# Dilated and memory attention in units of three head pairs, with keys regrouped and weighted sums a unit behind

## What was changed

Inside `attend_window` alone. The scores of a whole unit (six matmuls, or four for the memory branch) are issued in one batch, into PSUM tiles that hold two pairs in one bank. The weighted sums run one unit behind the transposes. The rings of the exponentials (S) and of the copied transposes (PT) go from four and two to six pairs. GpSimd copies the keys into a contiguous, regrouped array for dilation 4 and one for dilation 16 (eight pieces each, after the stores of units 4 to 19), and the dilated score matmuls read them from there; the queries, which are the weights of those matmuls, are still read at steps. To make room, the values of dilation 16 use the array of dilation 1, and are loaded after unit 31. The key loads are split at rows 256, 1024, 2048 and 3072 instead of every 1,024, and the two constants load after the first group. Cut to its core:

```diff
     units += [Unit("C", 0, 0, t) for t in range(NT)]
-    items = [(u, i) for u, U in enumerate(units) for i in range(U.pairs)]
     upto = [0]
     for U in units:
         upto.append(upto[-1] + U.pairs)
-    NI, NU = len(items), len(units)
-    GROUPS = NT // 8
+    NI, NU = upto[-1], len(units)
+    STARTS = (0, 256, 1024, 2048, 3072, SEQ)
+    GROUPS = len(STARTS) - 1
+    PIECES = 8
     FILL = 12
+    RING = 6
+
+    def group_of(t):
+        return max(g for g in range(GROUPS) if STARTS[g] <= t * P)
+
     with ExitStack() as ctx:
         def sb(name, shape, dt=F32):
             return ctx.enter_context(nc.sbuf_tensor("w_" + name, shape, dt))
...
-        akT, aq, cq = sb("akT", [P, SEQ]), sb("aq", [P, 3, SEQ]), sb("cq", [P, 2, SEQ])
-        v = [sb(f"v{d}", [P, NT, P]) for d in DILATIONS]
+        aq, cq = sb("aq", [P, 3, SEQ]), sb("cq", [P, 2, SEQ])
+        keys = [sb(f"keys{d}", [P, SEQ]) for d in DILATIONS]
+        v = [sb(f"v{d}", [P, NT, P]) for d in DILATIONS[:2]]
+        v.append(v[0])
         ckT, cv = sb("ckT", [P, 2, MEM]), sb("cv", [P, 2, MEM])
         ident, band, none = sb("ident", [P, P]), sb("band", [P, 2 * P]), sb("none", [P, 2 * P])
-        S = sb("S", [P, 4, 2, 2 * P])
-        PT = sb("PT", [P, 2, 4, P])
+        S = sb("S", [P, RING, 2, 2 * P])
+        PT = sb("PT", [P, RING, 4, P])
         o = sb("o", [P, 3, PW])
         linv = sb("linv", [P, 2, 4])
-        SC = [[ctx.enter_context(nc.psum_tensor(f"w_SC{a}{s}", [P, 2 * P], F32)) for s in range(2)]
+        SC = [[ctx.enter_context(nc.psum_tensor(f"w_SC{a}{s}", [P, 2, 2 * P], F32)) for s in range(2)]
               for a in range(2)]
         TP = [ctx.enter_context(nc.psum_tensor(f"w_TP{i}", [P, 4, P], F32)) for i in range(2)]
         OP = [ctx.enter_context(nc.psum_tensor(f"w_OP{i}", [P, 8, HD], F32)) for i in range(2)]
...
+        def score(i, s):
+
+            return SC[i // 2][s][:, i % 2, :]
+
+        def scored(u, i):
+
+            return 2 * (upto[u] + (i + 1 if i == 2 else 2))
...
             for g in range(GROUPS):
-                rows = slice(1024 * g, 1024 * (g + 1))
+                rows = slice(STARTS[g], STARTS[g + 1])
...
-                sp.dma_start(across(akT[:, rows]), turned(T_AK)).then_inc(keys_in[g], 16)
+                sp.dma_start(across(keys[0][:, rows]), turned(T_AK)).then_inc(keys_in[g], 16)
                 for i in range(3):
                     sp.dma_start(across(aq[:, i, rows]), turned(T_AQ + i)).then_inc(keys_in[g], 16)
-                sp.dma_start(v[0][:, 8 * g:8 * g + 8, :], scr["akv"][rows, P:2 * P].rearrange("(t p) c -> p t c", p=P))\
-                    .then_inc(keys_in[g], 16)
-            for which in (1, 2):
+                sp.dma_start(v[0][:, STARTS[g] // P:STARTS[g + 1] // P, :],
+                             scr["akv"][rows, P:2 * P].rearrange("(t p) c -> p t c", p=P)).then_inc(keys_in[g], 16)
+                if g == 0:
+                    sp.dma_start(ident[:, :], ins["ident"]).then_inc(const_in, 16)
+                    sp.dma_start(band[:, :], ins["band"]).then_inc(const_in, 16)
+
+            def dilated_values(which):
                 d = DILATIONS[which]
                 view = scr["akv"][:, P:2 * P].rearrange("(n p r) c -> r p n c", p=P, r=d)
                 for r in range(d):
                     nb = NT // d
                     sp.dma_start(v[which][:, r * nb:(r + 1) * nb, :], view[r, :, :, :]).then_inc(v_in[which], 16)
+
+            dilated_values(1)
...
+            sp.wait_ge(pv_done, upto[NT])
+            dilated_values(2)
...
+            def gather(which, piece):
+
+                d, n = DILATIONS[which], SEQ // PIECES
+                if which == 1 and piece == 0:
+                    for g in range(GROUPS):
+                        pool.wait_ge(keys_in[g], 80)
+                m = SEQ // d
+                if n <= m:
+                    r, at = piece * n // m, piece * n % m
+                    src = keys[0][:, r + d * at:r + d * (at + n - 1) + 1:d]
+                    pool.tensor_copy(keys[which][:, piece * n:(piece + 1) * n], src).then_inc(gathered, 1)
+                else:
+                    k = n // m
+                    src = keys[0][:, :].rearrange("p (m r) -> p r m", r=d)[:, piece * k:(piece + 1) * k, :]
+                    dst = keys[which][:, piece * n:(piece + 1) * n].rearrange("p (r m) -> p r m", r=k)
+                    pool.tensor_copy(dst, src).then_inc(gathered, 1)
+
...
                 else:
                     pool.dma_start(scr["o"][U.n * P:(U.n + 1) * P, 768:1024], o[:, u % 3, 0:4 * HD])\
                         .then_inc(stored[u % 3], 16)
+                if 4 <= u < 4 + 2 * PIECES:
+                    gather(1 + (u - 4) // PIECES, (u - 4) % PIECES)
             for i in range(3):
...
-            def loads(u, i):
+            def loads(u):
                 U = units[u]
-                if i:
-                    return
                 if U.kind == "C":
                     pe.wait_ge(c_in, 64)
                 elif U.which == 0:
-                    pe.wait_ge(keys_in[U.n // 8], 80)
+                    pe.wait_ge(keys_in[group_of(U.n)], 80)
                 else:
                     pe.wait_ge(v_in[U.which], 16 * DILATIONS[U.which])
-
-            def scores(k):
-                u, i = items[k]
+                    pe.wait_ge(gathered, PIECES * U.which)
+
+            def scores(u):
                 U = units[u]
-                loads(u, i)
-                if k >= 2:
-                    pe.wait_ge(s_biased, 2 * (k - 1))
-                for s in range(2):
-                    half = slice(HD * s, HD * s + HD)
-                    if U.kind == "C":
-                        query = cq[half, i, U.n * P:(U.n + 1) * P]
-                        key = ckT[half, i, :]
-                    else:
-                        d = DILATIONS[U.which]
-                        q0, q1 = U.r + d * P * U.n, U.r + d * (P * (U.n + 1) - 1) + 1
-                        query = aq[half, i, q0:q1:d]
-                        key = akT[half, q0 - d * P * (len(U.blocks) - 1):q1:d]
-                    pe.matmul(bank(k, s)[:, P * U.blocks[0]:2 * P], query, key, start=True, stop=True)\
-                        .then_inc(s_ready, 1)
-
...
-            def turn(k):
-                u, i = items[k]
-                U = units[u]
+                loads(u)
+                for i in range(U.pairs):
+                    if u and i != 1:
+                        pe.wait_ge(s_biased, 2 * min(upto[u], upto[u - 1] + (2 if i == 0 else 3)))
+                    for s in range(2):
+                        half = slice(HD * s, HD * s + HD)
+                        if U.kind == "C":
+                            query = cq[half, i, U.n * P:(U.n + 1) * P]
+                            key = ckT[half, i, :]
+                        else:
+                            d = DILATIONS[U.which]
+                            q0 = U.r + d * P * U.n
+                            k1 = U.r * (SEQ // d) + P * (U.n + 1)
+                            query = aq[half, i, q0:q0 + d * (P - 1) + 1:d]
+                            key = keys[U.which][half, k1 - P * len(U.blocks):k1]
+                        pe.matmul(score(i, s)[:, P * U.blocks[0]:2 * P], query, key, start=True, stop=True)\
+                            .then_inc(s_ready, 1)
+
+            def turn(u, i):
+                k = upto[u] + i
                 pe.wait_ge(exp_done, 2 * (k + 1))
                 if k >= 2:
                     pe.wait_ge(pT_ready, k - 1)
-                for b in U.blocks:
+                for b in units[u].blocks:
                     for s in range(2):
-                        mm = pe.transpose(TP[k % 2][:, 2 * b + s, :], S[:, k % 4, s, b * P:(b + 1) * P], ident[:, :])
+                        mm = pe.transpose(TP[k % 2][:, 2 * b + s, :], S[:, k % RING, s, b * P:(b + 1) * P], ident[:, :])
                 mm.then_inc(p_turned, 1)
 
-            def values(k):
-                u, i = items[k]
-                U = units[u]
+            def values(u, i):
+                U, k = units[u], upto[u] + i
                 pe.wait_ge(pT_ready, k + 1)
                 if i == 0 and u >= 2:
                     pe.wait_ge(o_out, u - 1)
...
                             h = i + 3 * s
                             nb = NT // DILATIONS[U.which]
                             val = v[U.which][:, U.r * nb + U.n + b - 1, s * HD:(s + 1) * HD]
-                        mm = pe.matmul(OP[u % 2][:, h, :], PT[:, k % 2, 2 * b + s, :], val,
+                        mm = pe.matmul(OP[u % 2][:, h, :], PT[:, k % RING, 2 * b + s, :], val,
                                        start=(b == U.blocks[0]), stop=(b == 1))
                 mm.then_inc(pv_done, 1)
 
-            def fill(k):
-
-                if k >= 2:
-                    pe.wait_ge(pT_ready, k - 1)
+            def fill():
+
                 for _ in range(FILL):
```

(116 more changed lines are left out.)

## The program it belongs to

```python
BATCH, SEQ, HEAD_DIM, MEM_LEN = 1, 4096, 64, 256
A_HEADS, A_KV_HEADS, C_HEADS = 6, 2, 4
DILATED_PATTERNS = ((128, 1), (512, 4), (2048, 16))

def _dilated_prompt(q, k, v, dil, n_back):
    f32 = jnp.float32
    N, S = q.shape[:2]
    G = A_HEADS // A_KV_HEADS
    blk = n_back
    span = dil * blk
    s_pad = -(-S // span) * span
    nb = s_pad // span

    def to_sub(a):
        a = jnp.pad(a.astype(f32), ((0, 0), (0, s_pad - S), (0, 0), (0, 0)))
        a = a.reshape(N, s_pad // dil, dil, a.shape[2], HEAD_DIM).swapaxes(1, 2)
        return a.reshape(N, dil, nb, blk, a.shape[3], HEAD_DIM)

    def band(a):
        a = to_sub(a)
        prev = jnp.pad(a, ((0, 0), (0, 0), (1, 0), (0, 0), (0, 0), (0, 0)))[:, :, :-1]
        return jnp.concatenate([prev, a], axis=3)

    qs = to_sub(q).reshape(N, dil, nb, blk, A_KV_HEADS, G, HEAD_DIM)
    kb, vb = band(k), band(v)
    s = jnp.einsum('brnqkgd,brnskd->brnkgqs', qs, kb) * HEAD_DIM ** -0.5
    qi = jnp.arange(blk)[:, None]
    si = jnp.arange(2 * blk)[None, :]
    dist = qi + blk - si
    band_ok = (dist >= 0) & (dist <= n_back)
    first = (jnp.arange(nb)[:, None, None] == 0) & (si[None] < blk)
    ok = band_ok[None] & ~first
    s = jnp.where(ok[None, None, :, None, None], s, -jnp.inf)
    m = jnp.max(s, axis=-1, keepdims=True)
    e = jnp.exp(s - m)
    l = jnp.sum(e, axis=-1, keepdims=True)
    o = jnp.einsum('brnkgqs,brnskd->brnqkgd', e / l, vb)
    lse = (m + jnp.log(l))[..., 0]
    o = o.reshape(N, dil, s_pad // dil, A_HEADS, HEAD_DIM).swapaxes(1, 2).reshape(N, s_pad, A_HEADS, HEAD_DIM)[:, :S]
    lse = lse.transpose(0, 1, 2, 5, 3, 4).reshape(N, dil, s_pad // dil, A_HEADS).swapaxes(1, 2).reshape(N, s_pad, A_HEADS)[:, :S]
    return o, lse

def _mix_dilations(results):
    o = jnp.stack([r[0] for r in results], axis=0)
    w = jax.nn.softmax(jnp.stack([r[1] for r in results], axis=0), axis=0)
    return jnp.sum(w[..., None] * o, axis=0)

def _cross_attend(q, mk, mv):
    f32 = jnp.float32
    N, T = q.shape[:2]
    s = jnp.einsum('nthd,nmhd->nhtm', q.astype(f32), mk.astype(f32)) * HEAD_DIM ** -0.5
    p = jax.nn.softmax(s, axis=-1)
    return jnp.einsum('nhtm,nmhd->nthd', p, mv.astype(f32)).reshape(N, T, C_Q)
...
    oa = _mix_dilations([_dilated_prompt(aq, ak, av, d, w // d) for w, d in DILATED_PATTERNS])
    oc = _cross_attend(cq, mk, mv)
```

## The kernel as it stood

| | before |
|---|---|
| runs, us | 6532.9, 6534.11, 6580.6 (median 6534.11) |
| span of the profiled execution, us (the page has no other time of it) | 6533.6 |
| TensorE matmul busy, whole span | 5883.1 us (90%) |
| VectorE, ScalarE, GpSimd busy, whole span | 3718.7, 2857.3, 92.3 us |
| the changed stage, about | from 1730 to 2567 us |
| in 1945 to 2180 us (mostly dilation 4), 235 us | TensorE busy 232.86, weight loads 163.03, VectorE 130.62, ScalarE 110.72 us |
| in 1830 to 1945 us (dilation 1), 115 us | TensorE busy 104.52, VectorE 69.81, ScalarE 58.47 us |
| granted TensorE clock in both | 1.00 |

### Profiler output for the unedited kernel

How to read it: one execution, slowest core, us unless ns; L and a number is a source line. 1 busy time by engine, 2 the same in 40 slices (tenths; PEclk the granted TensorE clock), 3 DMA queues, 4 the chain that set the end, 5 groups by cost and what they waited for, 6 DMA issues and landing times. The chain is left out here.

```text
span 6533.6 us, 79784 instructions
## 1 busy us (share of the span) xinstructions
PE 5883.1 (90%) x25717; PEld 3491.1 (53%) x25717; DVE 3718.7 (57%) x10807; ACT 2857.3 (44%) x6063; POOL 92.3 (1%) x172
## 2 busy tenths in 40 slices
PE   5999999999899997678888999999999999987998
PEld 2444444444466765445555555566666666743444
DVE  1111111111265554888889898888888888363554
ACT  1222222222254544445555666666666665421332
POOL 0000000000000000000000000000000000000000
PEclk8999999999899999789999999999999999988999
DMA  3111111111500002111100000000000000123443
GB/s 131 43 45 55 43 45 55 43 45 50 151 30 28 33 28 83 36 42 32 34 17 7 12 7 12 7 7 12 7 7 7 7 3 5 53 101 107 153 154 115
DMA packets 215253, 301.97 MB, mean 46 GB/s; under 512 B 38115, under 2 KB 169891, under 8 KB 213731
## 3 DMA queue, kind: packets, MB, share of 16 engines
q1 hardware_dynamic: 202514, 256.85, 12.3%
q0 software_dynamic: 12368, 40.71, 1.6%
HBM read 189.98 MB, written 120.08 MB: 47 GB/s over the span
## 5 line engine op out<-in xcount | busy, mean ns | idle before, releaser
L453 PE MATMUL t_zp<-t_w,t_xT 128*128 128x512 f32 (+1 forms) x3696 | 1444.4, 551 | 42.5 <-DVE t_w L406 42.5
L1008 PE MATMUL p_SC<-p_ikT,p_iq 128*128 128x512 f32 (+3 forms) x2272 | 1103.2, 590 | 251.2 <-DVE p_mc L1152 248.8
L453 PEld LDWEIGHTS t_zp<-t_w,t_xT 128*128 128x128 f32 x3696 | 662.9, 192 | 779.2 <-issue 736.4
L1035 PEld LDWEIGHTS p_OP<-p_bv,p_PT 128*128 128x128 f32 x6336 | 870.2, 198 | 387.5 <-issue 343.3
L1084 ACT ACTIVATE p_relu<-p_SC 128x512 f32<-128x512 f32 (+3 forms) x1136 | 629.7, 564 | 612.9 <-PE p_SC L1008 513.2
L999 PE MATMUL p_SC<-p_bkT,p_bq 128*128 128x512 f32 (+3 forms) x1728 | 847.6, 573 | 20.9 <-DVE p_mc L1152 20.6
L1008 PEld LDWEIGHTS p_SC<-p_ikT,p_iq 128*128 128x128 f32 x2272 | 418.0, 196 | 817.4 <-DVE p_mc L1152 462.5
L1035 PE MATMUL p_OP<-p_bv,p_PT 128*128 128x64 f32 x6336 | 835.4, 275 | 9.8 <-ACT p_PT L1075 9.7
L288 ACT ACTIVATE t_z<-t_zp,t_rstd 128x512 f32<-128x512 f32 (+1 forms) x231 | 146.6, 635 | 1312.1 <-PE t_zp L453 1312.1
L1075 ACT ACTIVATE p_PT<-p_TP 128x512 f32<-128x512 f32 (+3 forms) x864 | 485.1, 562 | 483.0 <-PE p_TP L1025 481.7
L1220 DVE TENSOR_SCALAR_CACHE_REDUCE p_Y<-p_X,p_col 128x1024 bf16<-128x1024 f32 (+7 forms) x624 | 686.2, 1104 | 1.8 <-issue 0.3
(11 more groups left out here) (254 smaller groups left out, 5403.0 us busy)
## 6 DMA issues: line engine op xcount, KB each, us to landing
scr_qkT<-t_qT SPq DMA_DIRECT2D x33, 960.0 KB, 3.7
scr_part<-w_o POOLq DMA_DIRECT2D x96, 198.0 KB, 2.2
f_part<-scr_part SPq DMA_DIRECT2D x32, 594.0 KB, 4.7
t_x<-in_x_prompt SPq DMA_DIRECT2D x32, 512.0 KB, 3.8
f_gate<-scr_gate SPq DMA_DIRECT2D x32, 512.0 KB, 7.8
f_x<-in_x_prompt SPq DMA_DIRECT2D x32, 512.0 KB, 3.5
out_y_p<-f_y POOLq DMA_DIRECT2D x32, 512.0 KB, 6.8
p_iq<-scr_qkT SPq DMA_DIRECT2D x120, 128.0 KB, 2.8
```

What stands on the lines that cost most here:

```text
L453: mm = pe.matmul(zp[(NZ * p + c) % 2][:, 0:n], xT[:, p, k, :], w[:, k, a:a + n], start=(k == 0), stop=(k == KD - 1))
L1008: pe.matmul(bank(ring["I", t, k])[:, 0:w], iq[:, t % 2, h, :], ikT[:, 512 * c:512 * c + w], start=True, stop=True).then_inc(s_ready, 1)
L1035: mm = pe.matmul(OP[n % 2][:, 0:HD], PT[:, m % 2, b, :], bv[:, 4 * g + b, s * HD:(s + 1) * HD], start=(g == 0 and b == 0), stop=(last and ...
```

## A guess before measuring

The prediction took the stage to be bound by TensorE; 53 + 9 us from contiguous keys and 35 us from the removed wait sum to 97 us, giving 6438 us, between 6405 and 6485.

## On the chip

The kernel now needs 1.0% more time.

The changed kernel takes 6610.48 us (median of 4 runs, 6603.98 to 6644.87) against 6539.09 us before; the ratio is 1.0104, with a 95% interval of 1.0061 to 1.0148. It is slower by 1%, where a gain of 1.5% was forecast. The profiled spans are 6533.6 us before and 6610.8 us after, 77.2 us apart.

The account below looks back on a forecast made before the run.

Parts of the forecast that it names:

- two gains on TensorE: Contiguous keys in dilated pairs, 53 + 9 us; no wait for VectorE's copy at dilation 1 and memory, 35 us.
- nothing else would come onto the path: In the stage, TensorE stays the bound; GpSimd's copies lie in idle time and VectorE has slack.
- VectorE and ScalarE set no rate: At dilation 1 and in the memory branch both are busy little more than half the time.
- The slower case: Batches line up badly: TensorE waits about 1.2 us in 128 units, costing 154 us, 6591 us; over 1% slower: chance 0.04.
- Contiguous keys: Dilated score matmuls: 0.4 us off 132 two-block pairs, 53 us, and 0.15 off 60 single-block pairs, 9 us.
- Order of the work: Weighted sums a unit behind: TensorE's 0.22 us wait goes from 160 pairs of dilation 1 and memory, 35 us.
- a pair can't go below its busy time of about 2.2 us: Full dilated pairs: this floor and strided queries limit the gain from contiguous keys to 0.4 us of up to 0.58.
- TensorE never idles at dilation 4: Dilation 4, with 16 taken for the same: a pair takes 2.68 us without idling, strided scores filling 1.28.
- Off the path: GpSimd's sixteen copies lie in its idle time, finish long before unit 32, and may slow VectorE a little.

## Looking back

### Why the prediction was wrong

The forecast was 6438 us, 97 us faster, from two gains on TensorE; measured were 71 us slower. (6534.11 less 97 is 6437; the 1 us has no weight.)

**The step that failed: nothing else would come onto the path.** The forecast said that VectorE and ScalarE set no rate, and put the wait for a free output buffer at nothing without a reason: it named neither the stores nor any buffer. The change enlarges the rings of the exponentials and of the transposes and leaves that of the unit outputs at three. But a unit's output buffer is now held longer at both ends. VectorE writes a row minimum into it with each masked copy of the scores (two for each pair), and with the scores of a whole unit in one batch the first of these comes earlier. The weighted sums run a unit behind, so the store comes later. At dilation 4 a unit took 8.06 us before, and from its first masked copy to the start of its store 13.0 us passed (2124.33 to 2121.16 + 2 x 8.06), 1.6 units. With four buffers a unit takes 5.75 us and it is 16.6 us (2049.45 to 2048.81 + 3 x 5.75), 2.9 units, and the store needs another 2.2 us to land: 18.8 us, where three buffers give 17.2.

This is the main cause of the measured outcome: with three buffers VectorE waited 337 us for stores in the dilated part and 99 us in the memory part, and TensorE idled behind it. With one more output buffer and nothing else the kernel took 6341.88 us, 0.9704 of before instead of 1.0104.

The wait closes a loop, which the unit that ran from 2060.88 to 2068.26 us shows. The store starts at 2060.88 and its landing lets VectorE go on at 2063.46, 2.58 us later. Four masked copies take until 2064.84, and two copies of transposes until 2066.04. The masked copies and exponentials of the third pair end at 2067.49, and then ScalarE copies the output (0.47 us); the next store starts at 2068.26. The weighted sums had ended 0.35 us before that output copy began: what it waited for were the next unit's exponentials, which stand ahead of it in ScalarE's order. Whether an output copy ahead of them would have helped was not tested. At its best the loop turns in 7.0 us for a full dilated unit and 5.7 for a memory unit, and TensorE's own work needs only 5.5 to 5.75 and 3.8, as the run with four buffers shows. Dilated units of a single block were 4.62 us apart before and 5.6 to 6.5 under the loop.

At the start of the stage it was worse: while the keys were being loaded, the first stores took 5.9 us to land instead of 2.2, and the first three units came 12.7, 12.6 and 9.9 us apart instead of 6.5 and 7.2 us. Before the change they took 5.5 us to land there too, and nothing waited for them.

**The slower case was named, with the wrong link.** The forecast's strongest way to the other side was that TensorE waits 1.2 us for a bias and exponential (a masked copy and what follows it) in each of 128 units, giving 6591 us. The measured 6610.48 is near that, but by luck: there is a wait in most units, but what ends it is the landing of a store, and four buffers remove it while all bias and exponential work stays. A slower kernel was given a chance of 4%; which buffers come free later had not been looked at.

**Contiguous keys: right in sum.** The forecast was 62 us: 0.4 us for each of 132 full pairs, 0.15 for each of 60 pairs of a single block. With four buffers, reading the keys in place cost 53.6 us: 0.44 us a full pair, but only 0.03 a pair of a single block. In the kernel as changed, TensorE was no longer what set the rate, so this gain mostly vanished: dilation 4 went from 244.9 to 234.8 us only.

**Order of the work: the direction right, its term too small.** The forecast was 35 us, from a wait of 0.22 us in the 160 pairs of dilation 1 and the memory branch, and nothing at dilations 4 and 16. With four buffers and the keys in place, which leaves the new order with its longer rings and the split loads, the kernel took 6395.47 us against 6531.15, 135.7 us less. By the stores, dilation 1 and memory gave 84 us and dilations 4 and 16 gave 65. Two statements of the forecast fail here. One is that a pair can't go below its busy time of about 2.2 us: at dilation 1 a pair takes 1.84 us in batches instead of 2.40, its scores 0.50 (1.50 for three pairs) in place of 0.93 with the wait, its transposes and sums 1.34 in place of 1.47. The other is that TensorE never idles at dilation 4: its matmuls don't, but before the change the weight loads of the sums waited 0.66 us in each full pair there for VectorE's copy (0.62 at dilation 1; 165.5 us from 1745 to 2445 us), and in the runs with four buffers that wait is gone. With keys in place a pair of dilation 4 takes 2.36 us instead of 2.68. How much of the gain comes from this wait, and how much from batches of equal matmuls, no run separates.

**Off the path, as forecast:** GpSimd's sixteen copies of the keys, 1.05 to 1.13 us each and all over by 1908 us, cost nothing that shows; the kernel with four buffers has them and runs dilation 1, where they lie, in 172.8 us, against 172.7 without them.

**The clock: not thought of.** The granted clock of the stage fell from 1.00 to 0.86 at dilation 4 and 0.76 in the memory branch. With extra matmuls in the idle time it was 0.99 again at dilation 4, and the dilated part was 10.6 us shorter, where the fourth buffer made it 198.7 us shorter. So the fallen clock is a consequence of the wait, and there by far the smaller share of its cost. The memory branch got no extra matmuls, so its share is not measured.

What remains open is why the stages behind took some 10 us longer in the profile after. From the last store of the stage to the end they took 3961.9 us before and 3972.3 us after, 3972.4 and 3972.8 us in the two runs with four buffers, but 3952.9 us in the run with the extra matmuls, which has the same code there.

### What to carry to other kernels

When a stage of a software pipeline is moved back by one step, or another is moved ahead, list every buffer that is held across them, up to the landing of the stores, and compare the time it is held with the length of its ring. Here it was held 1.6 units before and 2.9 units after, plus the landing, in a ring of three; a ring that was long enough for the old order became a loop that sets the rate of the new one. Look first at which ring the diff leaves alone. And where a change is slower than it should be, read who waits for a DMA: here one line of the waits, VectorE for a store, 94 times in a stretch of 96 units, named the fault, and one buffer of 1.6 KB a partition was worth 4%. Before calling an engine never idle, read its weight loads as well as its matmuls.

### What the runs showed of the hardware that was not expected

With idle times such as 1.45 us in a unit of 7 to 8 us, the granted clock fell from 1.00 to 0.50 again and again, in the case shown some 2 us after TensorE had resumed; twelve scores then took 2.88 us instead of 1.77. Filling the idle time with matmuls brought the mean from 0.86 to 0.99. Rows of 256 float32 keys read by a matmul at steps of four elements made the scores of a unit 1.33 us dearer (3.04 against 1.71), and a step of sixteen cost no more than that (1.25 us a unit), while rows of 128 such keys cost 0.09 us a unit and weights read at such steps about 0.21. Batches of equal matmuls ran closer together than alternating kinds: four score instructions took 0.70 us alone, and twelve 1.50 us until the next kind began.
